# Ten projection products of each RWKV round moved into the steps of the scan

### Which function is being tuned?

```python
h = _rmsnorm(x, p['norm1_g']) * (1 + sc1) + sh1
pr = h @ w_in[:, :RW_COLS]
ph = h @ w_in[:, RW_COLS:RW_COLS + HG_COLS]
pg = h @ w_in[:, RW_COLS + HG_COLS:]
out_r, srf, srb = _rwkv7_branch(pr, s_rw[:, 0], s_rw[:, 1], grid, p)
...
def step(s, inp):                       # RWKV-7, one token
    r_t, w_t, k_t, v_t, kk_t, a_t = inp
    sa = jnp.einsum('bhvk,bhk->bhv', s, -kk_t)
    s = (s * w_t[:, :, None, :] + sa[..., None] * (kk_t * a_t)[:, :, None, :]
         + v_t[..., None] * k_t[:, :, None, :])
    return s, jnp.einsum('bhvk,bhk->bhv', s, r_t)
```

### Which lines change?

One product stands at the end of each of the ten steps of the scan, behind the products that need only the next chunk's values and in front of the wait for the next state. In exchange the `fill` in front of the grams does 60 products in place of 68, and the one directly behind the scan 2 in place of 4. The list of products and their order stay.

```diff
@@ in scan(r), for j in range(NCH)
                     heads(sums_of(order[0][j]), cSA[0], Rb[0][:, order[0][j], :], start=False, part=True).then_inc(sem("y_sums"), 1)
                     if j + 1 < NCH:
                         from_values(j + 1)
+                    fill(1)
                 for d in both:
                     W(f"state_ready{d}", 11 * r + 11)
@@ in the round
                 mm.then_inc(sem("v_turned"), 1)
-                fill(68)
+                fill(60)
                 W("v_taken", r + 1)
                 W("kk_max", r + 1)
                 W("factors", 8 * r + 8)
@@
                 scan(r)
-                fill(4)
+                fill(2)
                 W("y_added", 2 * r + 2)
                 fill(4)
                 W("final_taken", 2 * r + 2)
```

### What did one profiled run look like?

How to read it: one execution, slowest core, us unless ns; L and a number is a source line. 1 busy time by engine, 2 the same in 40 slices (tenths; PEclk the granted TensorE clock), 3 DMA queues, 4 the chain that set the end, 5 groups by cost and what they waited for, 6 DMA issues and landing times. The chain is left out here.

```text
span 4408.8 us, 101635 instructions
## 1 busy us (share of the span) xinstructions
PE 4100.5 (93%) x47537; PEld 2411.9 (55%) x47537; DVE 1296.9 (29%) x2603; ACT 535.2 (12%) x1064; POOL 228.1 (5%) x490
## 2 busy tenths in 40 slices
PE   5999999999999997999999789999959999999995
PEld 2676777677677765777777545544433333333331
DVE  1133352533525332344455521111131112112112
ACT  1022222221212221011111000000110000000001
POOL 1010101101011011000000000000000000000000
PEclk7899999999999998999999899999979999999997
DMA  9221121211112112212121058852269999999997
GB/s 356 67 60 48 54 59 40 64 48 54 50 49 64 46 55 67 59 51 61 51 61 51 22 201 290 272 203 62 77 245 368 384 386 400 391 390 396 390 390 275
DMA packets 414712, 734.05 MB, mean 166 GB/s; under 512 B 16270, under 2 KB 259284, under 8 KB 391380
## 3 DMA queue, kind: packets, MB, share of 16 engines
q1 hardware_dynamic: 405364, 686.12, 43.4%
q0 software_dynamic: 8928, 41.43, 3.3%
HBM read 686.59 MB, written 40.89 MB: 165 GB/s over the span
## 5 line engine op out<-in xcount | busy, mean ns | idle before, releaser
L550 PE MATMUL psR<-hT,slot 128*128 128x320 f32 x3584 | 1033.9, 441 | 6.8 <-PEq L346 6.2
L550 PEld LDWEIGHTS psR<-hT,slot 128*128 128x128 f32 x3584 | 663.7, 190 | 276.5 <-issue 17.6
L1170 PE MATMUL psH<-hT,slot 128*128 128x320 f32 x1536 | 428.7, 437 | 18.7 <-PEq L55 18.7
L1170 PEld LDWEIGHTS psH<-hT,slot 128*128 128x128 f32 x1536 | 289.3, 191 | 135.6 <-issue 20.9
L1170 PE MATMUL psH<-hT,whg 128*128 128x320 f32 x1024 | 283.4, 433 | 0.0
L1461 PE MATMUL psM<-branches,slot 128*128 128x512 f32 x512 | 265.6, 601 | 8.3 <-PEq L55 8.3
L1170 PEld LDWEIGHTS psH<-hT,whg 128*128 128x128 f32 x1024 | 192.4, 190 | 77.1
L2055 DVE SCALAR_TENSOR_TENSOR slot<-slot,psE 128x512 f32<-128x512 f32 (+1 forms) x32 | 16.3, 551 | 584.9 <-ACT slot L2015 584.9
L612 PEld LDWEIGHTS psR<-X 32*32 32x32 f32 x12160 | 132.0, 107 | 81.1 <-issue 80.3
L968 DVE TENSOR_TENSOR X<-X,psR 128x160 f32<-128x160 f32 x128 | 41.1, 321 | 456.5 <-ACT X L844 384.3
L612 PE MATMUL psR<-X 32*32 32x32 f32 (+1 forms) x12160 | 154.1, 200 | 13.3 <-issue 13.2
(11 more groups left out here) (376 smaller groups left out, 4734.7 us busy)
## 6 DMA issues: line engine op xcount, KB each, us to landing
slot<-in_w_in SPq DMA_DIRECT2D x83, 1024.0 KB, 5.8
hT<-in_ada_w SPq DMA_DIRECT2D x64, 1024.0 KB, 8.3
hT<-in_moe_w_gate SPq DMA_DIRECT2D x48, 1024.0 KB, 19.6
branches<-in_moe_w_up SPq DMA_DIRECT2D x48, 1024.0 KB, 18.7
mergedT<-in_moe_w_gate SPq DMA_DIRECT2D x45, 1024.0 KB, 20.7
mergedT<-in_moe_w_down SPq DMA_DIRECT2D x40, 1024.0 KB, 20.3
hT<-in_moe_w_down SPq DMA_DIRECT2D x40, 1024.0 KB, 20.3
branches<-in_moe_w_down SPq DMA_DIRECT2D x40, 1024.0 KB, 23.4
```

What stands on the lines that cost most here:

```text
L550: mm = nc.tensor.matmul(ps[:, 2 * (n % 2) + h, 0:HALF], w[n % SLOTS][:, k, :], S["hT"][:, k, h * HALF:(h + 1) * HALF], start=(k == 0), sto ...
L1170: mm = nc.tensor.matmul(ps[:, b + h, 0:HALF], w[i][:, k, :], S["hT"][:, k, h * HALF:(h + 1) * HALF], start=(k == 0), stop=(k == KT - 1))
```

### How fast was the old version?

| | before |
|---|---|
| time, median of 3 | 4411.61 us (4410.52 to 4414.44) |
| the profiled execution: its time, its span | 4410.6 us, 4408.8 us |
| TensorE busy | 4100.5 us (93%) |
| VectorE busy | 1296.9 us (29%) |
| ScalarE busy | 535.2 us (12%) |
| GpSimd busy | 228.1 us (5%) |
| granted TensorE clock, mean of the core | 0.967 |

### What happened to the run time?

New time over old: 1.0026, so close to no change.

| | before | after |
|---|---|---|
| time, median of 13 | 4409.97 us (4405.94 to 4414.44) | 4422.48 us (4417.41 to 4423.99) |
| span of the profiled execution | 4408.8 us | 4421.0 us |
| TensorE busy | 4100.5 us (93%) | 4110.1 us (93%) |
| granted TensorE clock, mean | 0.967 | 0.967 |

The ratio of after to before is 1.0026 with a 95% interval of 1.0018 to 1.0035: 12.5 us slower, 4.5 us outside the range on the slow side. The number of instructions is the same (101635), and so is the clock; what changed is where the moved products stand.

What follows compares the result with a forecast made beforehand. TensorE bounds both places touched, the scan being a serial loop through it. About 4.9 us saved less 4.2 us added nets 0.7 us in seven rounds, 5 us, with 1 to 3 us in the last: 4404 us, range 4390 to 4418.

Steps and rivals of the forecast that it cites:

- The products in front of the grams lie on the path and save 4.33 us a round: In front of the grams: removing eight products saves 4.33 us a round, leaving 0.7 us of room behind the last factor.
- The two products behind the scan are worth about half, 0.6 us: Behind the scan: two products fewer save about 0.6 us, as the second copy of the final state ends at 1518.97.
- Eight steps pay 0.541 us less 0.09 us of waiting, with some tenths for entering and leaving, 4.2 us a round in all: In the scan: eight steps add 3.6 us, with entering and leaving 4.2 us a round (3.8 to 5.2).
- the one ahead of the restart and the last one hide part of theirs: In the scan: the step ahead of the restart and the last step hide part of their added product's cost.
- Strongest way to the other side: 0.2 us more in each of 70 steps, 4419 us: In the scan: changing between quarter-array and full-array products costs 0.2 us more in 70 steps, 14 us, giving 4419 us.
- Pauses without a visible releaser may shrink: In the scan: pauses that no visible engine releases may shrink as well; no size given.
- In the last round the eight products go into the inverse and 1 to 3 us are kept: Last round: projections run out before the scan, so eight products only move into the inverse, worth 1 to 3 us.

### Why was the prediction wrong?

The change made the kernel 12.5 us slower (4409.97 to 4422.48 us, ratio 1.0026, interval 1.0018 to 1.0035); 4404 us, within 4390 to 4418, had been forecast. Ten projection products a round (a 128x128 tile of weights by 320 tokens each, on TensorE's full array) went into the scan, a loop of ten steps that works in 64x64 tiles, quarters of the array. The main cause: a projection product inside a scan step costs 0.79 us of a serial loop (1.38 to 2.17 us a step, in every plain step of the seven rounds that have one), while the same product in the long run in front of the grams is worth 0.541 us. The move buys 4.52 us a round and pays 6.09.

- *The products in front of the grams lie on the path and save 4.33 us a round.* Right. 4.30 us in each of eight rounds, and 0.72 us of room to the last factor, where 0.7 had been forecast.
- *The two products behind the scan are worth about half, 0.6 us.* Right in direction, too high: 0.22 us. The forecast held the second copy of the final state for the limit. TensorE now waits for VectorE's `ysum` instead, 0.51 us, and the copy, done 0.29 us before the sums, holds nothing up.
- *Eight steps pay 0.541 us less 0.09 us of waiting, with some tenths for entering and leaving, 4.2 us a round in all.* This is the step that failed. "Some tenths" was put on the whole round, 0.6 us; it belongs on each visit. The quarter-array group ahead starts at 1511.72 and takes 0.12 us to issue, the full-array product starts at 1511.95, and the next quarter-array product at 1512.68: 0.11 us of gap, and 0.73 us for 0.541 us of streaming, so 0.30 us a visit. Before the change the gap at this place was 0.05 us by the same starts (1501.14 and 0.12 us of issue, then 1501.31), and 0.11 + 0.73 - 0.05 is the 0.79 us that a step grew. Seven products a round paid it, the two around the restart of the state cost 1.21 us together and the last one about 0.3, 7.0 us in all. That the one ahead of the restart and the last one hide part of theirs was forecast rightly. With the ten products as five pairs, a step with a pair took 2.75 us and the kernel 4411.62 us. With a full-array product of a fifth of the columns in each step, a step still took 1.79 us. With the same arithmetic in quarter-array products it took 1.83 us, 0.34 us below the full-array one (that kernel as a whole took 4456.45 us, with pauses of TensorE besides). The Trainium skill, "TensorEngine Tiling (Array Packing)", section "Tiling Modes", says that changing the tiling mode drains TensorE and gives no time for it. The steps agree: the gap opens ahead of the full-array product and not ahead of the quarter-array ones, and the price is 0.3 to 0.4 us a visit here. Not all of it belongs to the change of tiling. The first two records of the visit, and the first two behind the wait for `ysum`, where the full array stands on both sides:

```profile
1511.95 0.54 PE L550 MATMUL psR<-hT,slot 128*128 128x320 f32 x1
1512.32 0.43 PE L550 MATMUL psR<-hT,slot 128*128 128x320 f32 x1
...
1533.37 0.54 PE L550 MATMUL psR<-hT,slot 128*128 128x320 f32 x1 [0.51 <-DVE ysum L1001]
1533.74 0.43 PE L550 MATMUL psR<-hT,slot 128*128 128x320 f32 x1
```

  Both pairs start 0.37 us apart, where records follow at 0.27 us in the long run: 0.10 us of the 0.30 are paid at a start from rest as well. In both places the weight load starts only with the product, which fits; no run separates it further. The other 0.2 us, the gap ahead and the 0.36 us from the second record to the next group in place of 0.27, stand only where the tiling changes.
- *Strongest way to the other side: 0.2 us more in each of 70 steps, 4419 us.* The mechanism was named and was the right one; its price was 0.3 us and not 0.2, and it should have been in the sum. The trace of the kernel before had it, in the grams, where two products stand between quarter-array groups:

```profile
1591.20 0.65 PE L564 MATMUL psR<-cident,KR 64*64 64x64 f32 x32
1591.78 1.34 PE L550 MATMUL psR<-hT,slot 128*128 128x320 f32 x4
1593.05 1.10 PE L564 MATMUL psR<-BC,KR 64*64 64x128 f32 x32
```

  Two products take 1.27 us from their start to the next group, 0.19 us over 2 x 0.541 us, and the 32 small records ahead, at 0.12 us for eight, leave a gap of 0.10 us before them.
- *Pauses without a visible releaser may shrink.* Right: with the usual shortest length of each the nine intervals between the scan's state updates would sum to 12.1 us, and they took 13.0 us in the mean of seven rounds before, so 0.9 us a scan went in pauses; after, all plain steps are 2.16 or 2.17 us. Without these pauses to save the scan would have grown by 7.0 us, not by 6.09.
- *In the last round the eight products go into the inverse and 1 to 3 us are kept.* Too high: 4.30 us less in front and 3.14 us more in the inverse would be 1.2 us, but 0.86 us more went between the inverse and the sums behind the scan, and about 0.3 us was kept.

The sum: seven rounds of 6.09 - 4.30 - 0.22 = 1.57 us make 11.0 us, and the last round is within 0.3 us of even. Against the measured 12.5 us some 1.5 us are left, and their cause stays open. The stretch from the grams to the scan took 0.67 us a round more in the profiled execution after (96.67 us against 96.00), in pauses that stand in other rounds in every trace; the four other kernels tried had 95.5 to 97.5 us there. What stands behind the eight rounds took 3.5 us less in that execution. With the scan part alone taken back, the ten products put behind the scan instead, the kernel took 4409.67 us, ratio 1.0000 (0.9991 to 1.0010), so the loss comes with the products in the scan.

### What carries over to other kernels?

A filler product is free only in a wait that is longer than the product and its entry; ahead of a wait of under 0.1 us in a serial loop nearly all of it is paid. Where the loop works in quarter-array tiles, price each visit to the full array (0.3 us here) as a term of its own, and group products so that there are few visits. Read that price before the change from a place in the same trace where the two tilings already alternate, by starts and not by the lengths of records.

### What did the runs show of the hardware?

- A change from 64x64 tiles to the full array and back costs about 0.3 to 0.4 us in float32 at a granted clock of 1.00: 0.30 us by the starts around a product of 320 columns or a pair of them, 0.36 us around a product of 64 columns, 0.34 us by the step with the full array against that with quarter-array tiles of equal arithmetic (2.17 and 1.83 us). About 0.10 us of it is also paid where the full array starts behind a wait without a change of tiling: the first two records start 0.37 us apart there too, against 0.27 us in a long run.
- Four quarter-array products of 160 columns, one in each quarter, take 0.28 us together (1346.28 to 1346.84 for two such sets), as long for the same arithmetic as the full array, whose product of twice the columns takes 0.541 us.
- TensorE's pauses without a releaser, 0.9 us in each scan before, were gone from the seven scans with a full-array product in every step or in every second step, and took more time with sixteen more small records a step (10.3 us in 18 pauses against 5.6 us in 13, over all quarter-array groups of the kernel). What makes them stays open.
